# Hybrid retention, Fourier and attention step: the retention output centred through its values, and modulation products moved by one job

## What was changed

- `centre` and its constant are gone. The values of the retention (rv) are centred per head as VectorE takes them from PSUM, with sums over 64 columns; the states that come in (ret_s0) are centred when they are copied. The context's values are also kept as they are (rv_ctx), for the states that are an output.
- The squares and the gate product read the retention sums where they lie; three of the four outputs stay in pair A, the fourth is summed in pair C. Pair A is free for the next output when VectorE has done the gate product (o_gated), not when ScalarE has copied it.
- `variances`, `early_turn` and the uses of pair C and D that they belong to stand elsewhere in the order.
- Modulation products come at job j with tiles 2(j - 2) instead of 2(j - 1), and in the three jobs that are four row blocks long they stand ahead of the third block. The turned rows come one job later, and VectorE adds the bias (`gains`) behind its rotation and powers, not ahead of them.

```diff
--- before.py
+++ after.py
...
@@ -86,12 +86,12 @@
 
 
 
-C_USE = uses("qbc0", "mod0", "qbc1", "qbc2", "qbc3", "kbc", "vt", "mod1", "sctx", "rkt0", "rkt1",
-             "pk0", "pk1", "tcx", "mod2", "ocx", "at00", "at01", "pk2", "pk3", "four0", "four1", "mod3", "pk4", "cen0", "pk5", "pk6",
-             "at10", "pk7", "cen1", "at11", "nt0", "cen2", "nt1", "cen3",
+C_USE = uses("qbc0", "qbc1", "mod0", "qbc2", "qbc3", "kbc", "vt", "sctx", "mod1", "rkt0", "rkt1",
+             "pk0", "pk1", "tcx", "ocx", "at00", "mod2", "at01", "pk2", "pk3", "four0", "four1", "mod3", "pk4", "pk5", "pk6",
+             "at10", "pk7", "at11", "nt0", "nt1", "o3",
              "sum2a", "bc2a", "sum1a", "bc1a")
 D_USE = uses("st0", "rot0", "st1", "rot1", "st2", "rot2", "st3", "rot3", "st4", "rot4", "kct", "kcache",
-             "u0", "ty0", "u1", "by0", "ty1", "by1", "ty2", "by2", "ty3", "by3", "by4", "sum2b", "bc2b", "sum1b", "bc1b")
+             "u0", "ty0", "ty1", "u1", "by0", "by1", "ty2", "by2", "ty3", "by3", "by4", "sum2b", "bc2b", "sum1b", "bc1b")
 NC, ND = len(C_USE), len(D_USE)
 
 RS_USE = uses("q0", "q1", "q2", "q3", "k", "r0", "r1", "r2", "r3", "n2a", "n2b", "n1a", "n1b")
...
@@ -265,6 +267,7 @@
         psum = ctx.enter_context(nc.psum_tensor("psum", [P, 8, 512], F32))
         pair = [psum[:, 2 * i:2 * i + 2, :].rearrange("p b n -> p (b n)") for i in range(4)]
         PA, PB_, PC, PD = pair
+        O_PLACE = [PA, PA, PA, PC]
         S_OUT = [psum[:, e, :] for e in range(2)]
...
@@ -915,8 +918,9 @@
                         for i, n in enumerate(chunks):
                             for e in range(2):
                                 rows_ = slice(HD * e, HD * e + HD)
+                                cols = slice(P * t + HD * e, P * t + HD * e + HD)
                                 ins = mm(PD[rows_, 256 * r + HD * i:256 * r + HD * i + HD], k_dec[:, r, n, rows_],
-                                         rv[:, n, P * t + HD * e:P * t + HD * e + HD])
+                                         rv_ctx[:, cols] if n == 0 else rv[:, n, cols])
                     give("D", ins)
 
...
@@ -940,6 +944,16 @@
                     elif i >= 2:
                         early_peak(i - 2)
 
+                def beside(u):
+                    more = {U_RK: beside_rk, U_FX: beside_fx}.get(u)
+
+                    def between(i):
+                        if i == 2:
+                            mod_tiles(L, 4 * u - 4)
+                        if more:
+                            more(i)
+                    return between
+
                 for u in range(U_GF):
                     for t in range(2):
                         if u:
@@ -950,18 +964,15 @@
 
                             if t == 0:
                                 split_wait(L, 2 * u + 2)
-                            token_job(u, range(4) if t == 0 else [4], (0, 256), t,
-                                      {U_RK: beside_rk, U_FX: beside_fx}.get(u) if t == 0 else None)
+                            token_job(u, range(4) if t == 0 else [4], (0, 256), t, beside(u) if t == 0 else None)
                         elif u == U_DFT:
                             dft_job(t)
                         else:
                             tile(u, t, between=(lambda: rotate(2 * u + t - 3)) if 3 <= 2 * u + t <= 6 else None)
                         j = 2 * u + t
-                        if 1 <= j <= 12:
-                            mod_tiles(L, 2 * (j - 1))
-                        elif j >= 14:
+                        if j >= 2 and j not in (2 * U_RK, 2 * U_RV, 2 * U_FX):
                             mod_tiles(L, 2 * (j - 2))
-                        if j >= 5 and j % 4 == 1 and j < 18:
+                        if j >= 6 and j % 4 == 2:
                             mod_turned(L, j // 4 - 1)
 
...
@@ -1006,12 +1017,14 @@
                     t, r = s // 2, s % 2
                     if s == 0:
                         pair_free(L, 0, U_GF)
+                    elif s < 3:
+                        pe.wait_ge(o_gated, 3 * L + s)
                     else:
-                        pe.wait_ge(o_copied, 4 * L + s)
+                        take("C", L, "o3")
                     pe.wait_ge(adec_ok, 4 * L + 2 * t + 2)
                     for n in range(NT):
                         for e in range(2):
-                            ins = mm(PA[HD * e:HD * e + HD, P * n:P * n + P],
+                            ins = mm(O_PLACE[s][HD * e:HD * e + HD, P * n:P * n + P],
                                      rv[:, n, P * t + HD * e:P * t + HD * e + HD], a_dec[e][:, r, P * n:P * n + P],
                                      n in (0, 4), False)
                     ins.then_inc(adec_used, 1)
@@ -1022,15 +1035,11 @@
                     for n in range(4):
                         for e in range(2):
                             rows_ = slice(HD * e, HD * e + HD)
-                            ins = mm(PA[rows_, P * (n + 1):P * (n + 2)], ret_st[rows_, r, n, :],
+                            ins = mm(O_PLACE[s][rows_, P * (n + 1):P * (n + 2)], ret_st[rows_, r, n, :],
                                      q_dec[rows_, r, P * n:P * n + P], False, True)
+                            if s == 3 and n == 0 and e == 0:
+                                give("C", ins)
                     ins.then_inc(o_ps, 1)
-
-                def centre(s):
-                    pe.wait_ge(o_copied, 4 * L + s + 1)
-                    take("C", L, f"cen{s}")
-                    mm(PC[:, 0:512], cst("center"), o_sb[:, 0:512])
-                    give("C", mm(PC[:, 512:TOK], cst("center"), o_sb[:, 512:TOK]))
 
                 def variances(s):
...
@@ -1074,19 +1083,18 @@
                 gate_part(1, q0)
                 early_peak(4)
                 gate_part(1, q1)
-                centre(0)
+                variances(0)
                 within(1)
                 across(1)
                 early_peak(5)
                 gate_part(1, q2)
                 early_peak(6)
                 gate_part(1, q3)
-                variances(0)
                 at_product(1, 0)
                 gate_part(2, q0)
                 early_peak(7)
+                variances(1)
                 gate_part(2, q1)
-                centre(1)
                 updates(1)
                 gate_part(2, q2)
                 at_product(1, 1)
@@ -1095,21 +1103,17 @@
                 pe.wait_ge(st_ok, 2 * L + 2)
                 within(2)
                 across(2)
-                variances(1)
+                early_turn(0)
                 gate_part(3, q0)
-                early_turn(0)
+                early_turn(1)
+                spread_powers(1)
                 gate_part(3, q1)
-                centre(2)
-                spread_powers(1)
+                variances(2)
                 within(3)
                 across(3)
-                variances(2)
                 gate_part(3, q2)
-                early_turn(1)
                 gate_part(3, q3)
                 spread_powers(2)
-                centre(3)
-
 
                 def peak(n, b):
...
@@ -1550,7 +1554,7 @@
                             chain.link(ins)
                             act.sem_inc(y_ok, 1)
                             act.sem_inc(free, 1)
-                        if j >= 4 and j % 4 == 0:
+                        if j >= 5 and j % 4 == 1:
 
                             r = j // 4 - 1
                             act.wait_ge(m_used, MT * L + KD * r + KD + 2)
@@ -1563,13 +1567,11 @@
                     act.activation(gates[f % 2][f // 2].rearrange("p (h n) -> p h n", h=2), halves(1),
                                    ACT.Silu).then_inc(a_free if f % 2 == 0 else b_free, 1)
 
-                def copied_out(s):
+                def squared(s):
                     act.wait_ge(o_ps, 4 * L + s + 1)
-                    act.activation(o_sb[:, :], PA[:, 0:TOK], ACT.Copy).then_inc(o_copied, 1)
-
-                def squared(s):
-                    act.wait_ge(c_done, NC * L + C_USE[f"cen{s}"] + 1)
-                    act.activation(o_sq[:, :], PC[:, 0:TOK], ACT.Square).then_inc(osq_ok, 1)
+                    if s:
+                        act.wait_ge(d_done, ND * L + D_USE[f"ty{s - 1}"] + 1)
...
@@ -1622,11 +1624,9 @@
                 act.wait_ge(c_done, NC * L + C_USE["mod2"] + 1)
                 act.activation(mod_rows[:, :], mod_ps, ACT.Copy).then_inc(m_rows_ok, 1)
                 four_copied(1)
-                copied_out(0)
                 squared(0)
-                copied_out(1)
+                squared(1)
                 gate_out(1)
-                squared(1)
                 leading_q(0)
                 leading_q(1)
                 gate_out(2)
@@ -1635,13 +1635,11 @@
                     act.wait_ge(w_landed[h], 32 * UNITS * L + 32 * (U_OUT + 1))
                     act.wait_ge(job_done, JOBS * L + 2 * U_OUT + 1)
                     act.activation(w_hi[:, U_OUT % 2, 1024 * h:1024 * h + 1024], w_stage[:, h, :], ACT.Copy).then_inc(w_hi_ok, 1)
-                copied_out(2)
```

(82 more changed lines are left out.)

## The program it belongs to

```python
def _head_group_norm(o):                      # per head, over 64 values
    mu = jnp.mean(o, axis=-1, keepdims=True)
    var = jnp.mean(jnp.square(o - mu), axis=-1, keepdims=True)
    return (o - mu) * lax.rsqrt(var + NORM_EPS)

def step(state, inp):                         # retention, one chunk of 128 tokens
    qb, kb, vb = inp
    a = jnp.einsum('bhid,bhjd->bhij', qb, kb) * inner_decay
    o = jnp.einsum('bhij,bhjv->bhiv', a, vb) + jnp.einsum('bhid,bhdv->bhiv', qb * q_decay, state)
    state = chunk_decay * state + jnp.einsum('bhjd,bhjv->bhdv', kb * k_decay, vb)
    return state, o

# in each layer
mod = jax.nn.silu(c) @ w_mod[layer] + b_mod[layer]      # six rows of 1,024, for context and latent
h = _rms_norm(x, norm1_w) * (1.0 + sc1) + sh1
q, k, v, rq, rk, rv, gf, gb, fx = jnp.split(h @ w_in, split_pts, axis=-1)
# q and k: RMS norm and rotary; attention; Fourier mixing of fx
o_f, s_f = _retention_chunkwise(rq, rk, rv, _ret_log_gamma(5.0), s0_f)                      # forward
o_b, s_b = _retention_chunkwise(rq[:, ::-1], rk[:, ::-1], rv[:, ::-1], _ret_log_gamma(5.5), s0_b)
ret = jax.nn.silu(gf) * _head_group_norm(o_f) + jax.nn.silu(gb) * _head_group_norm(o_b[:, ::-1])
x = x + g1 * (jnp.concatenate([attn, ret, four], axis=-1) @ w_out)
x = x + g2 * _conv_ffn(_rms_norm(x, norm2_w) * (1.0 + sc2) + sh2, w_up, conv_w, conv_b, w_down)
```

## Where the time went without the edit

| | |
|---|---|
| time, median of 3 runs | 1741.81 us (1737.2 to 1742.0) |
| profiled execution, its own time | 1740.87 us |
| its span | 1739.0 us |
| TensorE matmul busy | 1679.5 us, 97% |
| TensorE weight load busy | 1532.8 us, 88% |
| VectorE busy | 960.1 us, 55% |
| ScalarE busy | 591.7 us, 34% |
| GpSimd busy | 163.7 us, 9% |
| mean granted TensorE clock | 0.989 |

### One profiled run, no edit

The page is one execution under the profiler, slowest core; times in us unless marked ns, Lnnn a source line. Parts: engine busy times, 40 slices in busy tenths (PEclk is TensorE's granted clock), DMA queues, the critical chain, the costliest instruction groups (busy, mean ns, idle before and its releaser), DMA issues.

```text
span 1739.0 us, 30706 instructions
## 1 busy us (share of the span) xinstructions
PE 1679.5 (97%) x11901; PEld 1532.8 (88%) x11901; DVE 960.1 (55%) x1444; ACT 591.7 (34%) x1062; POOL 163.7 (9%) x140
## 2 busy tenths in 40 slices
PE   6999999999999999999999999999999999999998
PEld 4888885499999999999988888747999999999997
DVE  4324547857654663366563254686676466436654
ACT  5413226426322331233261232552543233213322
POOL 2010007500000000000001000462000000000000
PEclk9999999999999999999998999999999999999999
DMA  9554501023233223222233533102222312222222
GB/s 317 191 180 157 185 2 55 10 95 114 74 127 122 72 75 119 73 73 72 73 126 127 206 126 118 55 1 79 67 63 70 92 52 82 85 73 72 73 73 74
DMA packets 174340, 169.58 MB, mean 98 GB/s; under 512 B 10382, under 2 KB 160996, under 8 KB 173344
## 3 DMA queue, kind: packets, MB, share of 16 engines
q1 hardware_dynamic: 171456, 159.55, 28.8%
q0 software_dynamic: 2784, 8.65, 1.4%
HBM read 159.78 MB, written 8.39 MB: 97 GB/s over the span
## 4 chain that ended last, share of the span: by engine, by line
PE 82%; DVE 8%; DMA 3%; ACT 3%; issue 2%; SPq 1%; DVEq 0%; ACTq 0%; POOLq 0%; POOL 0%
PE psum L561 81%; DMA m_stage<-in_w_mod_dram 2%; DVE mx L2125 1%; SPq L455 1%; ACT w_hi L1398 1%; DMA m_first<-in_w_mod_dram 1%; DMA w_stage<-in_w_in_dram 1%; ACT hf L1701 1%; DVE r_bc L2142 1%; DVE w_lo L1828 1%; DVE cv L2439 0%; DVE cv L2437 0%; SPq L448 0%; DVE nbx L2137 0%; DVE o_raw L2149 0%
## 5 line engine op out<-in xcount | busy, mean ns | idle before, releaser
L561 PE MATMUL psum<-act_hi,w_hi 128*128 128x320 f32 x2048 | 502.3, 315 | 8.6 <-DVE act_lo L2160 4.3
L561 PE MATMUL psum<-act_lo,w_hi 128*128 128x320 f32 x2048 | 492.8, 310 | 0.0
L561 PE MATMUL psum<-act_hi,w_lo 128*128 128x320 f32 x2048 | 492.4, 310 | 0.0
L561 PEld LDWEIGHTS psum<-act_hi,w_hi 128*128 128x128 f32 x2048 | 349.7, 189 | 22.9 <-issue 14.9
L561 PEld LDWEIGHTS psum<-act_hi,w_lo 128*128 128x128 f32 x2048 | 350.8, 189 | 0.0
L561 PEld LDWEIGHTS psum<-act_lo,w_hi 128*128 128x128 f32 x2048 | 350.8, 189 | 0.0
L1398 ACT ACTIVATE w_hi<-w_stage 128x1024 fp32r<-128x1024 f32 x186 | 187.6, 1047 | 195.2 <-PE psum L561 131.6
L1828 DVE TENSOR_TENSOR w_lo<-w_stage,w_hi 128x1024 fp32r<-128x1024 f32 x192 | 227.6, 1222 | 39.1 <-ACT w_hi L1398 33.3
L561 PE MATMUL psum<-g_hi,w_hi 128*128 128x320 f32 x704 | 172.5, 311 | 5.3 <-DVE g_lo L2445 5.3
L561 PE MATMUL psum<-g_hi,w_lo 128*128 128x320 f32 x704 | 171.3, 310 | 0.0
L561 PE MATMUL psum<-g_lo,w_hi 128*128 128x320 f32 x704 | 171.2, 310 | 0.0
(11 more groups left out here) (277 smaller groups left out, 1958.0 us busy)
## 6 DMA issues: line engine op xcount, KB each, us to landing
w_stage<-in_w_up_dram SPq DMA_DIRECT2D x176, 256.0 KB, 3.7
m_stage<-in_w_mod_dram SPq DMA_DIRECT2D x64, 512.0 KB, 4.7
w_stage<-in_w_down_dram SPq DMA_DIRECT2D x80, 256.0 KB, 3.3
w_stage<-in_w_in_dram SPq DMA_DIRECT2D x72, 256.0 KB, 5.6
m_first<-in_w_mod_dram SPq DMA_DIRECT2D x8, 1024.0 KB, 11.2
w_stage<-in_w_out_dram SPq DMA_DIRECT2D x32, 256.0 KB, 3.7
m_next<-in_w_mod_dram POOLq DMA_DIRECT2D x16, 512.0 KB, 5.2
x_keep<-x SPq DMA_DIRECT2D x2, 2560.0 KB, 12.3
```

Of the source, the lines that this page charges most:

```text
L561: return pe.matmul(out, lhs, rhs, start=start, stop=stop, skip_group_check=True)
```

## Measured

Slower: a run takes 2.8% more time than it did.

The kernel after takes 1789.17 us, median of 4 runs (1781.56 to 1793.24), against 1740.37 us for the kernel before, also the median of 4 runs (1737.2 to 1742.0). The ratio is 1.0282, with a 95% interval of 1.0258 to 1.0306: slower by 49 us, where 1726 us was predicted.

What follows compares the result with a forecast made beforehand. TensorE, busy for 97% of the span, was taken to set the time. Savings of 9.4 + 4 + 3.5, put at about 16.5 us, led from 1741.8 to about 1725.5; predicted 1726 us, range 1719 to 1735.

Steps and rivals of the forecast that it cites:

- the centring products: Retention output, four in each of two layers: removing these 1.17 us products from TensorE saves 9.4 us.
- the wait of job 5: TensorE waits 1.98 us for a cell VectorE frees after its rotation; rotation first saves about 4 us over both layers.
- half of the waits for modulation loads: Modulation products wait 7.5 us for loads in 12 places; running one job later saves 3.5 us.
- the strongest way to the other side: Later tile release delays weight loads; TensorE stalls some 2 us in most of 16 jobs, 1752 us; slower 0.04.
- The output bank, held until the gate product: Retention output bank, held until VectorE's gate multiply, is free some 4 us after the sums; little time comes back.
- The estimate of 2 us more on VectorE a layer: Centring the values once on VectorE adds 2 us a layer there, in jobs with slack.

## Review

### Why the prediction was wrong

**What set the outcome.** The kernel became slower by 49 us (1740.4 to 1789.2) because modulation tiles and weights are loaded through one queue of SyncE, in program order. A tile is only issued when an earlier tile's buffer is free, and the products that free it came one job later, so the weights behind the tiles were issued late. With nothing changed but the order of that queue, so that the weights wait for the same job as before, the kernel took 1737.7 us, 51.5 us less: the whole loss and some 3 us more. Putting the products back in their old jobs instead gave 1748.6 us, and moving products and turned rows late in the old kernel gave 1788.3 us, the whole loss without the centring.

**The step that failed: a late load and how it reaches TensorE.** The prediction added up three savings, the centring products, the wait of job 5 and half of the waits for modulation loads, and forecast 1726 us; it put the late weights at nothing in this sum. It had named them, as the strongest way to the other side, with 4% for any slowdown and a price of 2 us in most jobs, 1752 us. The mechanism was named rightly; its chance and its price were far too low, and the measured price was the 51.5 us above. TensorE did not wait for the late weights, which it needs only two jobs later. ScalarE and VectorE did: their split of a load, in two parts, stands ahead of other small work in their in-order programs. In job 8 VectorE stood 13.6 us in front of the split, and the key normalisation behind it came so late that TensorE stood idle for 9.7 us in the middle of a job, in job 11 for another 7.8 and in job 14 for 4.4; the second layer repeated it. TensorE's waits put down to VectorE's queue are 51.6 us in all, against 8.0 before. Not all of job 11 and job 14 is the queue's: with the queue reordered, 2.7 and 2.9 us stay there, and they are the late bias's, below. It was the slack of the engines ahead of TensorE that had to be read: in the kernel before, ScalarE already waited 3.15 us for the same weights in the same place, so a load issued 7 us later had no slack to use up.

The Trainium skill, on the page "DMA: Bandwidth & Descriptors", section "Anatomy of one DMA — SWDGE (gpsimd) path", says that "any semaphore wait happens on the issuing sequencer before dispatch". The section is on loads issued by GpSimd; for SyncE's queue the trace agrees: SyncE's row of modulation loads lasts 12.62 us, ends 1.5 us after the products that it waited for began, and the weights are issued only then.

**The clock made it dearer.** Behind the longest wait the granted clock was 0.50, 1.2 GHz, for the first 4 us of work; the rotation took 2.08 us instead of 1.02. What this is worth shows against the kernel with only the queue reordered, which runs the same instructions on TensorE, VectorE and ScalarE. Its span is 50.4 us shorter (1737.6 against 1788.0). TensorE's waits put down to VectorE's queue are 35.7 us less (15.9 against 51.6), and its waits of 3.4 us for one line of ScalarE are gone. The same matmuls keep TensorE busy for 1672.0 us at a mean granted clock of 0.987, against 1684.5 us at 0.975: 12.5 us less. The three differences add up to 51.6 us. So waiting made about three quarters of the loss and the slower clock about a quarter. That the longer busy time is the clock's is inferred from the granted clock beside it; no run held the clock fixed. The page "TensorE: Matmul & The Clock Gate" of the Trainium skill, under "What's actually happening", says that "the default state is throttled, and activity releases the throttle"; the trace shows the same, 0.50 behind the idle stretch and 0.99 from 148 us on.

**The centring, 9.4 us.** The prediction took each product removed from TensorE, 1.17 us eight times, as saved, and put the work on VectorE "in jobs with slack". The size of the removed work was right and the slack was not there. With the centring through the values alone, on the old schedule, the kernel took 1742.9 us against 1739.3, ratio 1.0004 with an interval of 0.9981 to 1.0027: no gain shown. VectorE frees a pair of banks 2.80 us after it starts on the values instead of 1.23, and job 12 starts 1.95 and 2.28 us late for it; the update products wait 0.49 and the last squares 1.04 us in each layer. That is 7.3 us back; where the other 2 us went no run isolates, though the granted clock was 0.72 to 0.76 behind three of these waits in its profiled execution. The output bank, held until the gate product, cost TensorE nothing, as the prediction expected: no wait stands in front of the retention sums. The estimate of 2 us more on VectorE a layer was fair in size (0.42 + 1.22 + 1.22 in place of 1.23 for the large part), but it lay in front of a bank that TensorE wanted next.

**The rotation ahead of the turned rows, 4 us.** The wait of 1.98 us in job 5 of each layer did go. But the step left out what the bias, the small VectorE operation on the turned rows, holds: it frees pair C, whose users stand in a fixed order. Behind the rotation of job 6 it holds up the query broadcast for 0.9 us in each layer, in every kernel that has the move, so that 2.2 of the 4.0 us are left. Behind the long work of jobs 10 and 14 it came too late for the next user in jobs 11 and 14. Moved alone, turned rows and bias made the old kernel slower, 1746.7 us against 1739.3, with new waits of 1.9 and 2.8 us in the first layer and 1.6 and 2.8 us in the second. Setting this one operation of 0.17 us ahead in jobs 10 and 14, on top of the reordered queue, took the kernel from 1737.7 to 1725.9 us.

**The waits for modulation loads, 3.5 us.** Here the mechanism was right and the term too small: they fell from 7.5 to 0.8 us, by 6.7.

**The sum.** The prediction's three terms, 9.4, 4 and 3.5, add up to 16.9 us, not to the 16.5 that it went on with. With both side effects mended, the blocked queue and the late bias, the kernel took 1725.9 us, the forecast 1726. That is luck: the parts are others. By the traces TensorE had 9.4 us less work and 7 us or more less to wait for modulation loads; against that stand 1.3 us more for VectorE's queue (9.3 against 8.0), 2.1 us for the squares, 1.2 us for a weight split and some 0.7 us for ScalarE. That is an estimate of 11 to 12 us, where 13.4 were measured; the rest is not accounted for.

### What to carry to other kernels

When a consumer moves later, list everything that stands behind its buffer: first the later loads in the same issuing queue, then the engines that wait for those loads, then what stands behind that wait in their in-order programs. Read the slack at each of these steps in the trace before, not the share of busy time; here a wait of 3 us for a load on an engine that was 34% busy said that there was none. A cheap operation that frees a shared bank belongs ahead of the long ones, and work moved to an idler engine is only free if no bank or buffer is released behind it.

### What was not expected of the hardware

An idle stretch of 9.7 us on TensorE cost more than itself: the granted clock was 0.69 on average in the ten microseconds with the wait and 0.50 in the four after it, and a pair of rotation matmuls took 2.08 us instead of 1.02. In the kernel before, no stretch read from 100 to 204 us, in the same jobs of the first layer, had a granted clock under 1.00.

Short waits did it too, but not each time. Behind the wait of 2.86 us in the kernel with the queue reordered the clock was 0.55 over 7.6 us, and ten score matmuls took 2.39 us; with the bias set ahead, and 0.32 us of wait left, they took 1.38. In the kernel before, the wait of 1.98 us in job 5 was followed by a clock of 1.00 in the first layer and, in the second, by these stretches (from:to us, length, busy us of PE, PEld, DVE, ACT and POOL, granted clock, DMA share, GB/s):

```profile
945.20:947.20 2.00, 0.02 (x2) 0.04 (x1) 1.63 (x4) 1.63 (x2) 0.00 (x0) 1.00 0.87 254
947.20:949.00 1.80, 1.80 (x12) 1.78 (x14) 0.71 (x2) 0.00 (x0) 0.00 (x0) 0.69 0.81 312
949.00:951.00 2.00, 2.00 (x20) 1.73 (x18) 0.08 (x1) 0.00 (x0) 1.79 (x1) 0.50 0.01 2
```

So a term of a forecast that is read from a wait alone can be too small by the slow stretch behind it.
